# Stages of the first part in another order on all five engines, and another rotation of the PSUM banks

**Trace summary.** How to read it: one execution, slowest core, us unless ns; L and a number is a source line. 1 busy time by engine, 2 the same in 40 slices (tenths; PEclk the granted TensorE clock), 3 DMA queues, 4 the chain that set the end, 5 groups by cost and what they waited for, 6 DMA issues and landing times.

```text
span 711.2 us, 20872 instructions; the slowest of 8 cores (707.3 to 711.2 us)
## 1 busy us (share of the span) xinstructions
PE 653.7 (92%) x8363; PEld 483.6 (68%) x8363; DVE 530.8 (75%) x1260; ACT 480.3 (68%) x946; POOL 337.5 (47%) x396
## 2 busy tenths in 40 slices
PE   2665999898999999999999999999999999999986
PEld 1543867586788788777787768667667677585654
DVE  1678389999899999999887866964855786465534
ACT  4357488688989999967679768466657647464241
POOL 6467248985677785786663712511242143011010
PEclk9987799999999999999999999999999999999999
DMA  8987022345551053062679595352343332523212
GB/s 170 175 214 147 2 90 78 115 157 114 149 161 45 5 168 115 16 147 72 151 155 267 151 194 190 100 181 72 120 139 120 120 135 76 180 88 119 105 22 86
...
## 3 DMA queue, kind: packets, MB, share of 16 engines
...
## 4 chain that ended last, share of the span: by engine, by line
PE 71%; DVE 9%; ACT 6%; POOL 6%; issue 4%; DMA 4%; SPq 1%; DVEq 0%; POOLq 0%; ACTq 0%
PE psb L649 20%; PE psb L644 13%; PE psb L1009 8%; PE psb L671 8%; DVE t_EA L1395 2%; PE psb L1074 2%; PE psb L873 2%; PE psb L806 1%; PE psb L730 1%; PE psb L745 1%; DVE t_EA L1392 1%; POOL t_thp L1748 1%; PE psb L878 1%; PE psb L1052 1%; DMA t_EA<-xp 1%
## 5 line engine op out<-in xcount | busy, mean ns | idle before, releaser
L1395 DVE SCALAR_TENSOR_TENSOR t_EA<-psb,t_par,t_EA 128x256 f32<-128x256 f32 x288 | 119.7, 475 | 9.6 <-ACT t_EA L1147 9.2
L671 PE MATMUL psb<-t_EA,t_Wab 128*128 128x259 bf16 x768 | 102.3, 282 | 10.8 <-DVE t_EA L1395 7.3
L671 PEld LDWEIGHTS psb<-t_EA,t_Wab 128*128 128x128 bf16 x768 | 73.5, 101 | 27.4 <-DVE t_EA L1395 7.8
L1748 POOL TENSOR_TENSOR t_thp<-t_thp,t_EA 128x512 f32<-128x512 f32 (+1 forms) x54 | 63.6, 1178 | 49.8 <-ACT t_thp L1154 46.7
L649 PE MATMUL psb<-t_Wab,t_EA 128*128 128x512 bf16 (+2 forms) x392 | 78.8, 346 | 3.0 <-ACT t_kG L1209 0.9
L644 PE MATMUL psb<-t_xb,t_Wab 128*128 128x128 bf16 (+1 forms) x1088 | 64.7, 218 | 0.8 <-DVE t_DT L1658 0.8
L649 PE MATMUL psb<-t_Wab,t_xb 128*128 128x512 bf16 (+1 forms) x272 | 64.0, 379 | 0.0
L644 PE MATMUL psb<-t_EA,t_Wab 128*128 128x128 bf16 x1024 | 62.9, 219 | 0.3 <-ACT t_EA L1195 0.3
L1769 POOL TENSOR_SCALAR t_rst<-t_st 128x1 f32<-128x1 f32 (+1 forms) x17 | 3.8, 221 | 124.7 <-ACT t_EA L1315 65.2
L644 PEld LDWEIGHTS psb<-t_xb,t_Wab 128*128 128x128 bf16 x1088 | 60.1, 98 | 2.3 <-DVE t_DT L1658 1.3
L644 PEld LDWEIGHTS psb<-t_EA,t_Wab 128*128 128x128 bf16 x1024 | 59.0, 97 | 1.7 <-ACT t_EA L1195 0.8
...
## 6 DMA issues: line engine op xcount, KB each, us to landing
...
```

What stands on the lines that cost most here:

```text
L671: i = on.at(e.matmul(bank[b][:, 0:259], lhsT=WC(c)[:, j, k, :], rhs=XT[u % 2][:, k, :], start=(k == 0), stop=(k == 7)))
L1395: on.at(e.scalar_tensor_tensor(out=yv[k % 4], in0=bank[bk][:, r:r + 256], scalar=w, in1=yv[k % 4], op0=ALU.mult, op1=ALU.add)).then_inc(dv ...
L1748: on.at(e.tensor_tensor(out=pair_of(thp[:], W), in0=pair_of(thp[:], W), in1=pair_of(yv2(k), W), op=ALU.mult)).then_inc(pool_silu)
```

**Old kernel.**

| | before |
|---|---|
| median of three runs | 711.58 us |
| profiled execution, its own time | 712.73 us |
| its span on the slowest core | 711.2 us |
| spans of the 8 cores | 707.3 to 711.2 us |
| PE busy | 653.7 us (92%) |
| DVE busy | 530.8 us (75%) |
| ACT busy | 480.3 us (68%) |
| POOL busy | 337.5 us (47%) |

**Computes.**

```python
def causal_conv(u, hist, w):
    T = u.shape[1]
    up = jnp.concatenate([hist.astype(u.dtype), u], axis=1)
    y = up[:, 0:T] * w[0]
    for j in range(1, CONV_W):
        y = y + up[:, j:j + T] * w[j]
    return jax.nn.silu(y), up[:, -(CONV_W - 1):]

def ab_layer(h, ...):
    z = rms_norm(h, norm_g) @ w_in
    a_q, a_k, a_v, a_g, b_qkv, b_g, b_beta, b_alpha = split_cols(z, AB_WIDTHS)
    q = rms_norm(a_q.reshape(Bn, T, A_HEADS, A_HEAD_DIM), q_norm)
    k = rms_norm(a_k.reshape(Bn, T, A_KV_HEADS, A_HEAD_DIM), k_norm)
    o_a = swa_prompt(q, k, v, sinks)        # or swa_sample, with the cache
    o_a = o_a.reshape(Bn, T, A_WIDTH) * jax.nn.silu(a_g)
    c, new_hist = causal_conv(b_qkv, conv_hist, conv_w)
    bq, bk, bv = jnp.split(c, 3, axis=-1)   # then l2_norm of bq, bk
    beta = jax.nn.sigmoid(b_beta.astype(f32))
    g = -jnp.exp(a_log.astype(f32)) * jax.nn.softplus(b_alpha.astype(f32) + dt_bias.astype(f32))
    o_b, s_new = gated_delta_rule(bq, bk, bv, beta, g, s0.astype(f32), chunk)
    o_b = rms_norm(o_b, o_norm).reshape(Bn, T, B_WIDTH) * jax.nn.silu(b_g)
    y = h + jnp.concatenate([o_a, o_b], axis=-1) @ w_out

def pool_layer(h, ...):
    z = rms_norm(h, norm_g) @ w_in
    u, gate = z[..., :C_WIDTH], z[..., C_WIDTH:]
    # trailing means of u over 2/4/8/16 positions by channel group, minus u: pooled
    mixed = jnp.einsum('btgc,gcd->btgd', pooled, w_grp) * scale
    y = h + (mixed * jax.nn.silu(gate)) @ w_out
```

**Modification.** Only the five tables change. Up to about `AS.4` the words stand in another order on all engines; behind that the order is as before. On TensorE every word but the first few carries another bank, over the whole table: a stage takes the bank that has been free longest by a plan of the run. On GpSimd the quarter 3 of c0 is loaded ahead of the memsets and the other three behind the first norm (NA.1), q is loaded ahead of c2, and kv and the cache (LD.6, LD.8) stand ahead of the first SiLU (CB.1.0.0). On ScalarE NA.3, PQ.0, PK.0 stand ahead of most of the third convolution group; on TensorE PQ.0 and PK.0 stand ahead of PC.1.2.3. On VectorE NB.0 stands ahead of the taps. On SyncE the parameters (LI.3) are loaded ahead of the first tile.

```diff
 ORDER_PE = """
-NB.1:1 NB.2:5 PC.1.0.0:7 PC.1.0.1:6 PC.1.0.2:1 PC.1.0.3:4 NB.0:7 PC.0.0.0:6 PC.1.1.0:3 PC.1.1.1:0 PC.1.1.2:1 PC.1.1.3:4 PC.0.1.0:7
-PC.1.2.0:6 PC.1.2.1:5 PC.1.2.2:4 PC.1.2.3:1 PC.0.2.0:3 PQ.0:2 DT.0.0:3 PK.0:7 PQ.1:6 PK.1:3 PQ.2:0 PK.2:1 AT.0:5 MX:2 MY:2 AS.0.0.0:6
-NB.3:3 NB.4:2 AS.0.0.1:5 AS.0.0.2:6 AS.0.0.3:3 AS.0.0.4:4 AS.0.1.0:0 AS.0.1.1:7 AV.0.0:4 DY2.0:5 AS.0.1.2:3 AS.0.1.3:2 DV.0:1 DG.0.0:0
...
+NB.1:0 NB.2:1 PC.1.0.0:0 NB.0:1 PC.1.0.1:2 PC.1.0.2:1 PC.1.0.3:3 PC.0.0.0:2 PC.1.1.0:0 PC.1.1.1:1 PC.1.1.2:3 PC.1.1.3:2 PC.0.1.0:4
+PC.1.2.0:5 PC.1.2.1:2 PC.1.2.2:3 PQ.0:1 PK.0:0 PC.1.2.3:4 PC.0.2.0:6 DT.0.0:7 PQ.1:5 PQ.2:6 PK.1:7 AT.0:2 AS.0.0.0:0 AS.0.0.1:2 AS.0.0.2:4
+MX:3 PK.2:1 MY:3 AS.0.0.3:3 AS.0.0.4:5 AS.0.1.0:7 NB.3:0 AS.0.1.1:4 AS.0.1.2:3 AS.0.1.3:2 AV.0.0:5 DY2.0:1 AS.0.1.4:6 DG.0.0:0 G.0.0:2
...
 ORDER_ACT = """
-NA.1 NA.2 NB.1 NB.2 NA.0 NB.0 CA.1.0.0 CA.1.0.1 CA.1.0.2 CA.1.0.3 CB.1.0.0 PC.0.0.0 CA.0.0.0 CB.1.0.1 CA.0.0.1 CB.0.0.0 CA.0.0.2 CA.0.0.3
-CA.1.1.0 CB.0.0.1 CA.1.1.1 PC.0.1.0 CA.1.1.2 CB.1.1.0 CA.1.1.3 CB.1.1.1 CA.0.1.0 CA.0.1.1 CA.0.1.2 CB.0.1.0 CA.0.1.3 CA.1.2.0 CB.0.1.1
-CA.1.2.1 PC.0.2.0 CA.1.2.2 CA.1.2.3 PQ.0 CB.1.2.0 NA.3 DT.0.0 PK.0 NA.4 CA.0.2.0 PQ.1 NB.3 CB.1.2.1 CA.0.2.1 PK.1 AT.0 CA.0.2.2 NB.4 PQ.2
...
+NA.1 NB.1 NA.2 NA.0 NB.2 NB.0 CA.1.0.0 CA.1.0.1 CB.1.0.0 CA.1.0.2 CA.1.0.3 PC.0.0.0 CA.0.0.0 CB.1.0.1 CA.0.0.1 CB.0.0.0 CA.0.0.2 PC.0.1.0
+CA.0.0.3 CA.1.1.0 CA.1.1.1 CB.0.0.1 CA.1.1.2 CA.1.1.3 CB.1.1.0 CB.1.1.1 CA.0.1.0 CA.0.1.1 CA.0.1.2 CA.0.1.3 CB.0.1.0 CB.0.1.1 NA.3
+CA.1.2.0 CA.1.2.1 PQ.0 PK.0 DT.0.0 PC.0.2.0 CB.1.2.0 CA.1.2.2 CA.1.2.3 CA.0.2.0 CA.0.2.1 AT.0 PQ.1 PK.1 NB.3 PQ.2 NA.4 DY1.0 MW AS.0.0.0
...
 ORDER_DVE = """
-NB.1 NB.2 TP.1.0.0.0 TP.1.0.0.1 TP.1.0.0.2 NB.0 TP.1.0.1.0 TP.1.0.1.1 TP.1.0.1.2 TP.0.0.0.0 TP.0.0.0.1 TP.0.0.0.2 TP.0.0.1.0 TP.0.0.1.1
...
+NB.1 NB.2 NB.0 TP.1.0.0.0 TP.1.0.0.1 TP.1.0.0.2 TP.1.0.1.0 TP.1.0.1.1 TP.1.0.1.2 TP.0.0.0.0 TP.0.0.0.1 TP.0.0.0.2 TP.0.0.1.0 TP.0.0.1.1
...
 ORDER_POOL = """
-LD.7 LD.13 LD.0 LD.1 LD.2 LD.3 NA.1 NA.2 NA.0 LD.4 LD.5 HO.0.0 CB.1.0.0 CB.1.0.1 CB.0.0.0 LD.6 HO.0.1 CB.0.0.1 CB.1.1.0 CB.1.1.1 CB.0.1.0 LD.8 CB.0.1.1 CB.1.2.0 NA.3 LD.9 PK.0 HO.0.2 NA.4 CB.1.2.1 PK.1 LD.10 MZ PK.2 HA.2 CB.0.2.0 CB.0.2.1 SW.0 DY3.0 KD.0.0 NA.5 DK.0.0 L1.0 HA.3 PK.3 CB.2.0.0 CB.2.0.1 PK.4 CB.2.1.0 SW.1 SW.2 DY3.1 SW.3 CB.2.1.1 NA.6 KD.1.0 SK.0 DK.1.0 SK.1 DK.1.1 SK.2 CB.2.2.0 L1.1 PK.5 SK.3 HA.4
...
+LD.2 LD.7 NA.1 LD.13 LD.0 LD.1 LD.3 NA.2 NA.0 LD.5 LD.4 LD.6 LD.8 CB.1.0.0 HO.0.0 CB.1.0.1 CB.0.0.0 HO.0.1 CB.0.0.1 CB.1.1.0 CB.1.1.1
+CB.0.1.0 CB.0.1.1 PK.0 CB.1.2.0 HO.0.2 NA.3 PK.1 LD.9 MZ SW.0 LD.10 HA.2 PK.2 NA.4 NA.5 CB.1.2.1 DY3.0 CB.0.2.0 CB.0.2.1 DK.0.0 L1.0
...
 ORDER_SP = """
-LI.1 LI.3 LI.2 LI.9 LI.0 LI.4 LI.10 NA.1 LI.6 LI.7 LI.11 LI.8 LI.12 LI.5 NA.2 NA.3 NA.5 NA.4 SW.2 MX SW.3 CB.2.0.3 CB.2.1.3 SW.4 SW.5 AC.0 HO.0.2 NA.6 SK.0 SK.1 RI.2.1
...
+LI.3 LI.1 LI.2 LI.9 LI.10 LI.4 LI.0 NA.1 LI.11 LI.6 LI.7 LI.5 LI.8 LI.12 HO.0.2 NA.2 MX NA.3 NA.4 NA.5 SW.2 AC.0 SW.3 NA.6 CB.2.1.3 SW.4
...
```

More of the change, by code:

```diff
@@ new lines @@
+DW.0.0:6 DT.1.1:2 AV.1.1:5 PC.2.1.2:7 PC.2.1.3:5 AS.2.0.0:3 AS.2.0.1:4 AS.2.1.0:2 G.2.0:3 G.1.1:2 SW.0:74 PC.2.2.0:5 SW.1: AS.2.1.1:1
+DY2.1:0 PC.2.2.1:3 AV.2.0:2 SW.2: AT.3:0 DG.1.0:2 SW.3: DK.1.0:61 DG.1.1:2 DV.1:0 AS.3.0.0:5 NB.5:4 G.2.1:7 AS.3.0.1:2 DK.1.1:16
+PC.2.2.2:0 AV.2.1:3 SK.0:4 AS.3.1.0:2 NB.6:5 AS.3.1.1:1 PC.2.2.3:6 SK.1:2 AT.4:5 AC.1:1 PQ.5:5 AV.3.0:6 L1.1:0 PK.5:3 LR.1.2:4 PQ.6:0
+SK.2:1 LX.1.2:74 LR.1.4:2 PC.3.0.0:7 AC.2:4 LX.1.4:12 LR.1.8:6 SK.3:2 AS.4.0.0:4 PC.3.0.1:3 PC.3.0.2:1 LX.1.8:53 PC.3.0.3:7 AS.4.0.1:4
@@ new lines @@
+LR.1.16:6 PC.3.1.0:3 SO:5 LX.1.16:46 PC.3.1.1:2 LR.1.32:5 G.3.0:6 LX.1.32:75 PK.6:1 AV.3.1:4 PC.3.1.2:3 LC1.1:2 PC.3.1.3:5 LC2.1:4 G.4.0:6
+DW.1.0:2 AC.3:3 DT.2.0:5 DW.1.1:4 AV.4.0:0 PC.3.2.0:7 PC.3.2.1:6 AS.4.1.0:1 DT.2.1:3 SA.1.0:52 AS.4.1.1:0 G.3.1:1 NB.7:6 SB.1.0:75 G.4.1:3
+PC.3.2.2:1 AV.4.1:0 NB.8:2 AT.5:4 DY2.2:6 PC.3.2.3:5 DG.2.0:7 AS.5.0.0:4 DG.2.1:0 AS.5.0.1:6 AS.5.1.0:2 PC.4.0.0:4 AS.5.1.1:6 DK.2.0:27
+DK.2.1:15 AT.6:0 PC.4.0.1:6 SA.1.1:72 AV.5.0:1 SB.1.1:53 PQ.7:7 AS.6.0.0:0 AS.6.0.1:1 L1.2:2 PK.7:5 DV.2:1 LR.2.2:3 G.5.0:2 LX.2.2:06
@@ new lines @@
+AC.4:4 AV.5.1:3 AS.6.1.0:1 AS.6.1.1:4 PC.4.0.2:1 LR.2.4:2 PC.4.0.3:4 PC.4.1.0:3 LX.2.4:65 PC.4.1.1:7 AT.7:2 PQ.8:0 LR.2.8:4 G.6.0:1
+PC.4.1.2:2 PC.4.1.3:7 LX.2.8:31 PC.4.2.0:4 LR.2.16:5 AS.7.0.0:1 PK.8:3 PC.4.2.1:2 LX.2.16:75 PC.4.2.2:1 LR.2.32:6 G.5.1:7 LX.2.32:52
+AV.6.0:4 PC.4.2.3:0 OC.0.0:3 NB.9:6 LC1.2:4 G.6.1:3 AC.5:2 AS.7.0.1:1 LC2.2:0 DT.3.0:4 NB.10:5 OC.1.0:6 DW.2.0:7 G.7.0:0 AV.6.1:3 DW.2.1:1
+PC.5.0.0:5 PC.5.0.1:2 DT.3.1:3 SA.2.0:67 PC.5.0.2:1 PC.5.0.3:4 PQ.9:2 PK.9:7 AS.7.1.0:5 PC.5.1.0:3 PC.5.1.1:1 SB.2.0:40 G.8.0:5 AS.7.1.1:6
@@ new lines @@
+PC.5.1.2:0 AC.6:4 O.0.0:6 AT.8:2 AV.7.0:7 DY2.3:1 PC.5.1.3:4 DG.3.0:3 DG.3.1:6 G.7.1:1 AS.8.0.0:7 PQ.10:2 AV.7.1:7 DK.3.0:06 AS.8.0.1:4
+AS.8.1.0:3 DV.3:5 DK.3.1:70 SA.2.1:46 AV.8.0:7 L1.3:0 AT.9:1 AS.8.1.1:3 PC.5.2.0:4 LR.3.2:0 SB.2.1:37 LX.3.2:51 AS.9.0.0:0 PC.5.2.1:6
+LR.3.4:3 AS.9.0.1:1 G.8.1:7 LX.3.4:01 AC.7:3 AS.9.1.0:4 NB.11:6 AV.8.1:5 PC.5.2.2:0 LR.3.8:3 PC.5.2.3:4 LX.3.8:63 NB.12:1 PK.10:6
+LR.3.16:3 AS.9.1.1:5 LX.3.16:13 G.9.0:7 LR.3.32:0 PC.6.0.0:3 AC.8:4 PC.6.0.1:1 LX.3.32:52 PC.6.0.2:7 PC.6.0.3:6 LC1.3:0 PQ.11:4 LC2.3:1
@@ new lines @@
+AV.9.0:0 DT.4.0:3 DW.3.0:7 AV.9.1:6 PC.6.1.0:1 DW.3.1:0 PC.6.1.1:2 AT.10:5 G.10.0:3 DT.4.1:6 G.9.1:7 PK.11:2 PC.6.1.2:6 PC.6.1.3:0
+AS.10.0.0:7 AS.10.0.1:3 AS.10.1.0:1 G.10.1:5 NB.13:1 PC.6.2.0:0 NB.14:6 AV.10.0:3 DY2.4:7 AS.10.1.1:1 PC.6.2.1:2 AT.11:4 PC.6.2.2:7
+DG.4.0:3 PC.6.2.3:6 PQ.12:1 DG.4.1:0 AC.9:2 PK.12:4 G.11.0:3 AV.10.1:2 PC.7.0.0:0 AS.11.0.0:5 PC.7.0.1:3 PQ.13:6 AS.11.0.1:2 AC.10:7
+AS.11.1.0:4 AT.12:5 AS.11.1.1:1 DK.4.0:27 PK.13:0 DK.4.1:32 AV.11.0:1 PC.7.0.2:7 AS.12.0.0:3 AS.12.0.1:5 L1.4:4 AS.12.1.0:2 AV.11.1:3
@@ new lines @@
+PC.7.0.3:1 LR.4.2:4 PQ.14:5 O.0.1:4 AS.12.1.1:1 LX.4.2:76 PC.7.1.0:2 LR.4.4:0 PC.7.1.1:6 PC.7.1.2:1 AC.11:3 LX.4.4:40 PK.14:7 LR.4.8:2
+DV.4:0 PC.7.1.3:6 LX.4.8:42 PC.7.2.0:3 AV.12.0:0 G.12.0:1 PC.7.2.1:6 PC.7.2.2:0 PC.7.2.3:2 G.11.1:4 AT.13:6 G.12.1:3 NB.15:0 NB.16:6
+AS.13.0.0:2 AS.13.0.1:1 LR.4.16:0 AS.13.1.0:2 AS.13.1.1:1 PC.8.0.0:6 AV.12.1:5 PC.8.0.1:7 O.1.0:4 PC.8.0.2:5 PC.8.0.3:0 LX.4.16:12
+OC.1.1:7 PQ.15:6 LR.4.32:2 PK.15:1 AT.14:4 AV.13.0:7 O.1.1:3 SA.3.0:05 PQ.16:7 SB.3.0:50 PC.8.1.0:3 PC.8.1.1:4 AV.13.1:5 AC.12:0 O.2.0:2
@@ new lines @@
+OC.2.0:1 PK.16:6 AS.14.0.0:2 G.13.0:0 PC.8.1.2:1 G.14.0:5 PC.8.1.3:4 SA.3.1:73 AS.14.0.1:0 AS.14.1.0:6 PC.8.2.0:2 AS.14.1.1:0 PC.8.2.1:7
+PC.8.2.2:6 G.13.1:4 SB.3.1:51 LX.4.32:30 PC.8.2.3:7 AV.14.0:3 G.14.1:1 AV.14.1:0 AT.15:4 G.15.0:5 LC1.4:2 AS.15.0.0:4 O.2.1:7 AC.13:6
+AS.15.0.1:3 AS.15.1.0:2 AS.15.1.1:6 AT.16:0 OC.2.1:7 LC2.4:1 AV.15.0:5 DT.5.0:2 G.16.0:7 DW.4.0:1 O.3.0:0 DW.4.1:6 AV.15.1:3 AS.16.0.0:4
+DT.5.1:5 AC.14:2 AS.16.0.1:0 O.3.1:4 SA.4.0:61 G.15.1:5 SB.4.0:46 O.4.0:1 AS.16.1.0:6 DY2.5:0 G.16.1:4 OC.3.0:3 DG.5.0:2 DG.5.1:7 O.4.1:0
@@ new lines @@
+DK.5.0:17 DK.5.1:23 O.5.0:5 AS.16.1.1:2 AV.16.0:3 E2.0:7 O.5.1:0 DV.5:1 L1.5:6 EU.0.0:7 LR.5.2:2 EG.0.0:3 LX.5.2:02 SA.4.1:17 LR.5.4:0
+EU.0.1:6 E2.1:2 LX.5.4:57 EG.0.1:6 OC.3.1:3 LR.5.8:2 SB.4.1:75 EU.1.0:1 LX.5.8:06 EP.0.0:7 EP.0.1:5 LR.5.16:0 O.6.0:1 EM.0.0:6 LX.5.16:50
+E2.2:7 EM.0.1:2 EU.1.1:3 LR.5.32:4 EO.0.0:2 AV.16.1:3 LX.5.32:74 EO.0.1:0 LC1.5:4 EG.1.0:3 LC2.5:7 EG.1.1:4 DT.6.0:0 DT.6.1:3 EP.1.0:7
+DW.5.0:1 DW.5.1:2 EU.2.0:6 SA.5.0:51 O.6.1:0 EU.2.1:6 AC.15:5 EG.2.0:0 SB.5.0:12 OC.4.0:3 EP.1.1:6 DY2.6:4 EP.2.0:7 EG.2.1:1 EM.1.0:2
@@ new lines @@
+DG.6.0:5 DG.6.1:6 EM.1.1:0 O.7.0:4 O.7.1:1 EP.2.1:0 OC.4.1:2 DK.6.0:76 DK.6.1:53 EO.1.0:0 EO.1.1:5 E2.3:2 O.8.0:3 SA.5.1:67 EM.2.0:4
+L1.6:2 EU.3.0:6 LR.6.2:5 SB.5.1:24 EM.2.1:7 EP.3.0:6 EG.3.0:3 AC.16:1 LX.6.2:07 EO.2.0:4 LR.6.4:1 EO.2.1:7 LX.6.4:03 O.8.1:4 LR.6.8:7
+EU.3.1:3 E2.4:4 LX.6.8:07 EM.3.0:1 EG.3.1:6 LR.6.16:2 EP.3.1:3 DV.6:1 EU.4.0:4 EM.3.1:7 EU.4.1:6 LX.6.16:13 EG.4.0:2 EO.3.0:0 LR.6.32:7
+EP.4.0:3 E2.5:1 OC.5.0:6 EO.3.1:7 LX.6.32:20 EG.4.1:4 LC1.6:5 EU.5.0:3 EM.4.0:1 LC2.6:0 EG.5.0:5 DW.6.0:4 DT.7.0:1 DW.6.1:3 O.9.0:6
@@ new lines @@
+DT.7.1:0 OC.5.1:2 SA.6.0:74 EG.5.1:6 O.9.1:2 SB.6.0:14 EP.4.1:7 EU.5.1:3 O.10.0:5 EM.4.1:0 E2.6:7 DY2.7:6 O.10.1:3 DK.7.0:24 DG.7.0:1
+DG.7.1:7 EU.6.0:6 DK.7.1:07 EP.5.0:1 EO.4.0:3 EP.5.1:5 SA.6.1:70 L1.7:1 EO.4.1:5 EG.6.0:3 LR.7.2:4 EG.6.1:5 LX.7.2:64 EM.5.0:1 EM.5.1:3
+LR.7.4:0 EU.6.1:6 EP.6.0:1 SB.6.1:47 OC.6.0:2 EO.5.0:3 O.11.0:4 LX.7.4:37 EO.5.1:2 LR.7.8:5 DV.7:7 E2.7:3 LX.7.8:45 O.11.1:6 LR.7.16:3
+EU.7.0:5 LX.7.16:46 EU.7.1:3 EP.6.1:2 EP.7.0:0 LR.7.32:1 EM.6.0:5 EM.6.1:2 LX.7.32:31 EG.7.0:6 EP.7.1:2 OC.6.1:5 EO.6.0:0 LC1.7:7 EG.7.1:5
@@ new lines @@
+LC2.7:0 DT.8.0:6 O.12.0:7 DW.7.0:5 E2.8:0 EO.6.1:2 EM.7.0:1 DT.8.1:3 DW.7.1:4 EU.8.0:2 EU.8.1:5 EM.7.1:6 EG.8.0:7 SA.7.0:06 EO.7.0:1
+SB.7.0:46 O.12.1:0 DY2.8:5 EP.8.0:2 EO.7.1:3 DG.8.0:0 DG.8.1:5 E2.9:3 EP.8.1:0 EG.8.1:2 EM.8.0:5 EM.8.1:1 EU.9.0:7 DK.8.0:25 SA.7.1:30
```

(22 more changed lines are left out.)

149 lines of the change are left out of this document (51 added, 98 removed).

**Outcome.** New time over old: 1.0204, so slower.

The median went from 711.56 us (711.47 to 713.12) to 726.93 us (725.08 to 728.07), a ratio of 1.0204 with a 95% interval of 1.0182 to 1.0227: 14.5 us slower by the ratio (15.4 by the medians). Every core is later: their spans were 707.3 to 711.2 us and are 721.1 to 725.0 us. Each ratio is taken against executions of the kernel before made beside the run. The granted clock, averaged over the run, hardly moved (0.975 to 0.981 before, 0.968 to 0.979 after).

What follows compares the result with a forecast made beforehand. The prediction took TensorE as starved before 90 us and as the limit behind it. Gains of 1.5 and 2.5 us less 1 us of loss made -3 us: 708.6 us, range 703.5 to 713.0 us.

Steps and rivals of the forecast that it cites:

- the sum: Whole kernel: -1.5 us for cache loads, -2.5 us for the second hole, +1 us for the start, giving -3 us.
- 1.5 us for two cache loads: Middle of the convolution: loads of 0.57 and 0.90 us leave GpSimd's time on the chain, gaining 1.5 us.
- 2.5 us for a shorter stretch at low clock: Windows at 65 and 75 us: 5 us fewer of work at clock 0.50 would give back about 2.5 us.
- 1 us of loss for the start: Start: three quarters of the first weight are issued behind the first norm; taken as 1 us lost.
- The first hole: 32 to 40 us: TensorE works only 0.68 us; query and key work ahead of the last channel projection fills part.
- the 7.3 us: First hole, 32 to 40 us: a channel projection's wait for taps VectorE still reads from its bank; to be partly filled.
- the second hole: 60 to 65 us: TensorE works 0.96 us, then runs at clock 0.50; should come earlier and shorter, about 2.5 us back.
- The 1.9 us: Start of the kernel before: TensorE's wait, read as being for the first weight.
- the rival that the forecast named: Start: late first weight delays convolution 3 us, VectorE passes it on, low clock unchanged; about 713.5 us, no separate chance.
- later bank numbers matter little: Later part of the tables: TensorE being the limit there, the new bank numbers get no term in the sum.
- TensorE is the limit behind 90 us: Behind 90 us: TensorE is busy in nine tenths of nearly every slice, so early gains or losses reach the end nearly whole.

**Why the forecast was wrong.**

**The main cause.** The middle stretch of the new order, about 45 to 135 us, put alone into the kernel before, cost 9.6 us of the 14.5 (722.5 us, ratio 1.0135, 1.0119 to 1.0151). In it TensorE gets query, key and attention work early, and stages that other engines need come later. The loss is made late in the stretch and just behind it: with the whole change the same tap of VectorE (a multiply-add of the convolution) was 1.1 us late at 92 us, mean of eight cores, 5.5 us at 108, 4.8 at 128 and 11.7 at 153 us. On core 7 TensorE ran 451 matmuls from 136 to 170 us where it was 545, and VectorE was busy 28.33 us instead of 32.16. One link is shown by a run: with GpSimd's last half convolution of unit 2 put back behind four small stages the whole change cost 1.68% instead of 2.04%, 2.6 us less, and between 128 and 140 us the lag grew by 1.3 to 1.6 us on the eight cores instead of 3.7 to 4.5. What else in the stretch is to blame stays open, also whether it is its order or its bank numbers. Two candidates gave nothing: the last taps of unit 0 done ahead (727.3 us against 726.9), and with them the values' product of unit 0, which the change had put some 27 us later (727.5 us).

**The step that failed: the sum had no term for what comes behind 92 us.** It had one gain for each thing that moves forward (1.5 us for two cache loads, 2.5 us for a shorter stretch at low clock) and 1 us of loss for the start. At 92 us the changed kernel was 1.1 us late, so the terms that the sum had were wrong by about 4 us together; the other 11.8 us up to the 288th tap came where the sum had nothing. The diff showed that stages also move back, on the same lines as the gains: GpSimd's half convolution ahead of the norm of tile 7, and ScalarE's and VectorE's last channel group of unit 0 behind sample attention. The first is worth the 2.6 us; moving the second forward again gave nothing, so seeing a stage move back does not price it.

**The first hole was not filled.** The forecast took it that query and key work would fill part of the 7.3 us in which a channel projection waited for VectorE's taps. That hole stood ahead of the third projection of its group, and the diff puts query and key work behind the third. After the change the hole stood ahead of the first projection of the group and was 5.8 us long on core 7: the new banks had taken the wait for the taps away, and the weight of the group, now loaded behind that of the queries, landed late instead. VectorE was busy for 7.21 of the 8 us from 32 to 40 us, so it set the pace in either kernel.

**The 1.5 us for the cache loads did not show.** They left GpSimd's chain, as forecast. With the start of the tables alone, which moves them, VectorE's taps were 1.1 us late at 39 us and 0.9 us at 54 us: at most 0.2 us gained over the place where the loads had stood.

**The 2.5 us for the second hole came nearly in full, but not by its mechanism.** Between 54 and 92 us the lag fell from 3.1 to 1.1 us. The low clock did not get shorter, though: between 57 and 85 us it held for 17.9 us before and 18.8 us after, mean of eight cores. It was shorter on core 7, whose rows the forecast had read (20.5 and 17.1 us), and longer on core 0 (17.1 and 23.9 us). The Trainium skill, "TensorE: Matmul & The Clock Gate", section "What's actually happening", says that the throttled clock is the default and that activity releases it; the trace agrees on the two levels, 1.2 and 2.4 GHz, as 0.50 and 1.00, and on the fall after little work (2.13 us of work in 60 to 65 us on core 7).

**The start was mis-sized, and its cause was another.** It was taken as 1 us of loss, for a first weight that lands later. Alone it cost 2.9 us (715.1 us, ratio 1.0041, 1.0025 to 1.0057), and no core waited for that weight. The 1.9 us read as a wait for it were a wait for the third group's weight, which is 5.8 us after and 6.7 us with the start alone on core 7. The first channel projection did start 3.0 us later on that core, as in the rival that the forecast named, but because ScalarE waited 2.9 us for the sample's load ahead of the copy of tile 2. VectorE did not pass it all on, as the rival had it: its first tap was 4.7 us late and its 24th, at 39 us, 1.7 us (means of eight cores). The rival's 713.5 us has nothing of the middle stretch.

**That later bank numbers matter little was wrong.** With all orders as before and only those numbers as after, the kernel took 718.1 us (ratio 1.0082, 1.0053 to 1.0111), 5.8 us; taken back in the whole change they give back 4.3 us. The forecast reasoned that TensorE is the limit behind 90 us and put this at nothing. But 3.4 us of lag came between 128 and 153 us, in the first stages with the new numbers, where TensorE's waits for a bank grew (one product of the inverse waited 1.4 us for VectorE on core 7, where it waited 0.3). "Free longest" goes by a plan of the run; a bank that looks free longest may be one whose reader comes late. That last sentence is an argument; which banks make the 5.8 us was not tried. The Trainium skill, "Perfetto Trace Analysis", section "Matmuls", advises to rotate independent groups through different banks so that reading one out overlaps the next group. Both kernels do that over the same eight banks; here the choice among rotations was worth 0.8%.

**What the clock has to do with it.** A little. In the first 180 us the low clock lasted 31.5 us before and 33.7 us after, mean of eight cores; if all of the 2.2 us more had been TensorE's to wait for, half of it, about 1.1 us, would be lost (an estimate from these numbers). It lasted 44.4 us on core 0 where it was 30.7, 30.7 on core 1 where it was 27.3, and 30.7 on core 7 in both; core 7 ended 10.9 us later all the same. Where it falls matters: at 97 to 104 us, with half clock, the lag grew by about 1.5 us more than without.

**What stays open.** The parts alone add to 18.3 us and the whole is 14.5, so they seem to overlap, barely outside the intervals. Half of the middle stretch alone took 730.87 us, more than the whole change; VectorE waited 8.7 us for a load of the state where the two orders met, which neither whole order has.
